# Per-engine instruction lists for the second and the fourth layer of a four-layer transformer kernel

## The diff under test

The second layer's projection chunks come in the order q0, k0, v0, q1, k1, v1, and three engines get lists of their own (`PE_1`, `ACT_1`, `DVE_1`), which also cover the chunks that were written out ahead of `HEADS_1`. The fourth layer is turned into four lists (`PE_3`, `ACT_3`, `DVE_3`, `POOL_3`) that begin after the first projection chunk. There the head squares get a place of their own in `reg` instead of the shared `tmp`, the statistics get columns of their own, the power step of the latent heads is one for q and one for k instead of one for both, a drain of a transposed block goes to the engine whose list names it rather than by the parity of its number, and the two banks of a gate chunk are copied by ScalarE and VectorE instead of by ScalarE alone. Steps and operands are otherwise the same.

```diff
...
-    "w_qkv_o": ([(0, 512), (1024, 512), (512, 512), (1536, 512), (2048, 512), (2560, 512)], []),
+    "w_qkv_o": ([(0, 512), (1024, 512), (2048, 512), (512, 512), (1536, 512), (2560, 512)], []),
...
-BANK.update({DENSE["w_qkv_o"] + c: bank for c, bank in enumerate((2, 0, 2, 0, 2, 2))})
+BANK.update({DENSE["w_qkv_o"] + c: bank for c, bank in enumerate((2, 0, 2, 2, 2, 2))})
...
-HEADS_1 = [("unit", 4, 0), ("S", 0), ("SC", 0), ("unit", 4, 1), ("fill", 6), ("fill", 7), ("S", 1), ("T", 0), ("T", 1),
-           ("SC", 1), ("unit", 4, 2), ("S", 2), ("T", 2), ("T", 3), ("SC", 2), ("unit", 4, 3), ("take", 4),
-           ("S", 3), ("PV", 0), ("T", 4), ("T", 5), ("SC", 3), ("MIX", 0), ("unit", 5, 0), ("PV", 1),
...
+PE_1 = [("unit", 1, 0), ("unit", 1, 1), ("unit", 1, 2), ("unit", 1, 3), ("unit", 2, 0), ("prep", 0), ("unit", 2, 1),
+        ("prep", 4), ("unit", 2, 2), ("S", 0), ("prep", 5), ("unit", 2, 3), ("prep", 1), ("S", 1), ("unit", 3, 0),
+        ("unit", 3, 1), ("T", 0, 0), ("unit", 3, 2), ("unit", 3, 3), ("S", 2), ("T", 0, 1), ("T", 1, 0),
+        ("unit", 4, 0), ("T", 1, 1), ("S", 3), ("unit", 4, 1), ("unit", 4, 2), ("unit", 4, 3), ("PV", 0),
+        ("T", 2, 0), ("PV", 1), ("prep", 2), ("T", 2, 1), ("unit", 5, 0), ("prep", 6), ("PV", 2), ("prep", 3),
+        ("S", 4), ("unit", 5, 1), ("T", 3, 0), ("S", 5), ("prep", 7), ("T", 3, 1), ("unit", 5, 2), ("T", 4, 0),
+        ("S", 6), ("T", 4, 1), ("unit", 5, 3), ("T", 5, 0), ("S", 7), ("PV", 3), ("T", 5, 1), ("PV", 4), ("T", 6, 0),
+        ("out", 0, 0), ("T", 6, 1), ("PV", 5), ("T", 7, 0), ("T", 7, 1), ("out", 0, 1), ("PV", 6), ("PV", 7),
+        ("out", 0, 2), ("out", 0, 3)]
...
+ACT_1 = [("hi", 2, 0), ("hi", 2, 1), ("hi", 2, 2), ("take", 0), ("hi", 2, 3), ("hi", 3, 0), ("hi", 3, 1),
+         ("take", 1), ("D", 4), ("D", 0), ("hi", 3, 2), ("hi", 3, 3), ("E", 0, 0), ("hi", 4, 0), ("take", 2),
+         ("E", 0, 1), ("hi", 4, 1), ("E", 1, 0), ("C", 0, 0), ("hi", 4, 2), ("E", 1, 1), ("hi", 4, 3), ("take", 3),
...
+DVE_1 = [("lo", 2, 0), ("lo", 2, 1), ("take", 0), ("lo", 2, 2), ("ROT", 0), ("take", 1), ("ROT", 1), ("lo", 2, 3),
+         ("lo", 3, 0), ("lo", 3, 1), ("X", 0, 0), ("lo", 3, 2), ("X", 0, 1), ("take", 2), ("D", 5), ("D", 1),
+         ("lo", 3, 3), ("X", 1, 0), ("SC", 0, 0), ("lo", 4, 0), ("lo", 4, 1), ("SC", 0, 1), ("X", 1, 1),
...
+PE_3 = [("unit", 1, 0), ("unit", 1, 1), ("unit", 1, 2), ("unit", 1, 3), ("unit", 2, 0), ("F", 0), ("unit", 2, 1),
+        ("unit", 2, 2), ("unit", 2, 3), ("F", 1), ("unit", 3, 0), ("unit", 3, 1), ("prep", 0), ("prep", 1),
+        ("unit", 4, 0), ("prep", 2), ("unit", 5, 0), ("S", 0), ("unit", 5, 1), ("unit", 5, 2), ("S", 1),
+        ("unit", 5, 3), ("prep", 3), ("T", 0, 0), ("unit", 6, 0), ("unit", 6, 1), ("S", 2), ("T", 0, 1),
+        ("unit", 6, 2), ("T", 1, 0), ("unit", 6, 3), ("T", 1, 1), ("PV", 0), ("S", 3), ("prep", 4), ("unit", 7, 0),
+        ("T", 2, 0), ("PV", 1), ("prep", 8), ("prep", 5), ("unit", 7, 1), ("prep", 9), ("T", 2, 1), ("S", 4),
+        ("unit", 7, 2), ("PV", 2), ("T", 3, 0), ("T", 3, 1), ("S", 5), ("prep", 6), ("PV", 3), ("T", 4, 0),
+        ("unit", 7, 3), ("prep", 10), ("T", 4, 1), ("ODSUM",), ("prep", 7), ("prep", 11), ("S", 6), ("T", 5, 0),
+        ("PV", 4), ("OF",), ("T", 5, 1), ("S", 7), ("PV", 5), ("out", 0, 0), ("T", 6, 0), ("T", 6, 1), ("out", 0, 1),
+        ("T", 7, 0), ("T", 7, 1), ("PV", 6), ("PV", 7), ("out", 0, 2), ("out", 0, 3)]
...
+ACT_3 = [("take", 0), ("LAMX",), ("hi", 2, 0), ("hi", 2, 1), ("hi", 2, 2), ("hi", 2, 3), ("hi", 3, 0), ("hi", 3, 1),
+         ("take", 1), ("hi", 4, 0), ("SQ", "qd"), ("LH", 0), ("hi", 5, 0), ("hi", 5, 1), ("hi", 5, 2), ("take", 2),
+         ("SQ", "kd"), ("LH", 1), ("hi", 5, 3), ("take", 3), ("hi", 6, 0), ("hi", 6, 1), ("hi", 6, 2), ("D", 0),
+         ("take", 4), ("SQ", "qc"), ("D", 2), ("E", 0, 0), ("E", 0, 1), ("hi", 6, 3), ("E", 1, 0), ("take", 5),
+         ("SQ", "kc"), ("C", 0, 0), ("E", 1, 1), ("hi", 7, 0), ("C", 0, 1), ("E", 2, 0), ("E", 2, 1), ("hi", 7, 1),
...
+DVE_3 = [("take", 0), ("LAMD",), ("GT",), ("LS",), ("lo", 2, 0), ("lo", 2, 1), ("lo", 2, 2), ("lo", 2, 3),
+         ("lo", 3, 0), ("LAMS",), ("LSC",), ("take", 1), ("lo", 3, 1), ("lo", 4, 0), ("RED", "qd"), ("LL", 0),
+         ("lo", 5, 0), ("lo", 5, 1), ("SCL", "qd"), ("take", 2), ("ROT", "qd"), ("RED", "kd"), ("lo", 5, 2),
+         ("LL", 1), ("take", 3), ("SCL", "kd"), ("ROT", "kd"), ("take", 4), ("KCAT",), ("RED", "qc"), ("lo", 5, 3),
+         ("X", 0, 0), ("X", 0, 1), ("lo", 6, 0), ("D", 1), ("SC", 0, 0), ("SC", 0, 1), ("SCL", "qc"), ("X", 1, 0),
+         ("lo", 6, 1), ("take", 5), ("lo", 6, 2), ("D", 3), ("X", 1, 1), ("lo", 6, 3), ("SC", 1, 0), ("RED", "kc"),
...
+POOL_3 = [("POW", "lora"), ("POW", "qd"), ("POW", "kd"), ("POW", "qc"), ("POW", "kc"), ("ODP",), ("ODG",)]
...
+    lora_ss, lora_rs = small[:, 248:252], small[:, 252:256]
...
+    SQ_3 = {"qd": (16, 1024, HD), "kd": (20, 1024, HD), "qc": (8, 1536, MLA_D), "kc": (16, 1536, MLA_D)}
+    AT_3 = {"qd": 0, "kd": 16, "qc": 32, "kc": 48}
+
+    def squares_of(name):
+
+        b, n, w = SQ_3[name]
+        flat = reg[:, b:b + n // T, :].rearrange("p b t -> p (b t)")
+        return flat.rearrange("p (t h d) -> p t h d", t=NT, d=w)
...
-        power("lora", hrs[:, 0:4], hss[:, 0:4], 4)
-        power("qd", hrs[:, 4:20], hss[:, 4:20], 16)
-        power("kd", hrs[:, 20:36], hss[:, 20:36], 16)
-        power("mla", hrs[:, 0:32], hss[:, 0:32], 32)
...
+            if what == "POW" and at[0] == "lora":
+                power("lora", lora_rs, lora_ss, 4)
+            elif what == "POW":
+                lo = AT_3[at[0]]
+                power(at[0], hrs[:, lo:lo + 16], hss[:, lo:lo + 16], 16)
...
-        for name, src in (("qc", heads(lo_q, MLA_D)), ("kc", kcat)):
-            act.wait_ge(sem(name + "_in"), 1)
-            n.activation(tmp_heads(src), src, ACT.Square).then_inc(sem(name + "_sq"), 1)
...
+        def squares_3(name):
+
+            if name == "kc":
+                act.wait_ge(sem("kcat"), 1)
+                act.wait_ge(sem("qd_ms"), 1)
+                act.wait_ge(sem("kd_ms"), 1)
+            else:
+                d = DENSE_3[{"qd": 1, "kd": 2, "qc": 3}[name]][-1]
+                for t in range(NT):
+                    act.wait_ge(acc_free[t], d + 1)
+            n.activation(squares_of(name), heads_of(name), ACT.Square).then_inc(sem(name + "_sq"), 1)
+
+        def drain_3(k):
...
+            n.activation(reg[0:rows, 2 * k:2 * k + 2, :].rearrange("p b t -> p (b t)"), ps[0:rows, TB + f % 2, :],
+                         ACT.Copy).then_inc(t_drained[f % 2], 1)
...
-        drain("prep3", range(4, 8))
-        pair_transposed(3)
...
-        mla_sum("kc", kcat, 16)
-        signal(v.tensor_scalar(hss[:, 0:32], hss[:, 0:32], 1.0 / MLA_D, EPS_2, ALU.mult, ALU.add), "mla_ms")
...
-        gate(7)
-        pe.wait_ge(sem("mla_ready"), 1)
-        transpose_blocks("prep3", range(4, 8))
-        pair_transposed(3)
-        pe.wait_ge(sem("mla_ready"), 2)
-        transpose_blocks("prep3", range(8, 9))
-        drained(FILL["prep3", 8])
-        scores("attn3", 8)
...
+            for what, *at in PE_3:
+                if what == "unit":
+                    unit_of_3(*at)
+                elif what == "F":
+                    lora_turned(at[0])
+                elif what == "prep":
+                    pe.wait_ge(sem(("qd", "kd", "qc", "qc", "kc", "kc")[at[0] // 2] + "_ready"), 1)
+                    transpose_blocks("prep3", at)
+                elif what == "S":
+                    p = at[0]
+                    if p == 0:
+                        for t in range(NT):
+                            pe.wait_ge(acc_free[t], DENSE["w_ckv_b_2"] + 2)
+                    for k in (p // 2, 2 + p // 2) if p < 4 else (p, p + 4):
+                        emptied(FILL["prep3", k])
+                    scores("attn3", 2 * p)
...
```

More of the change, by code:

```diff
@@ L1089, in _ @@
[L1089 to L1098, removed]
@@ L1109, in gate_split @@
[L1109 to L1122, removed]
@@ L1157, in _ @@
[L1157 to L1165, removed]
-        pair_exponents(6)
-        pair_transposed(5)
-        out_split(0)
-        mix_high("attn3", 9)
@@ L1179, in _ @@
+        heads_3()
         projection_out("w_out_o_2")
@@ new lines, in lora_scale @@
+        def lora_scale():
+            dve.wait_ge(sem("lora_rstd"), 1)
+            for t in range(NT):
+                for k, (lo, w, gn) in enumerate(((0, 256, "g_cq_2"), (256, 128, "g_ckv_2"))):
+                    ins = v.scalar_tensor_tensor(out=z3[:, t, lo:lo + w], in0=z3[:, t, lo:lo + w],
+                                                 scalar=lora_rs[:, 2 * t + k:2 * t + k + 1], in1=gain(gn),
+                                                 op0=ALU.mult, op1=ALU.mult)
+            signal(ins, "lora_ready")
@@ new lines, in lambda_dots, with lambda_out @@
+        def lambda_dots():
+            for k in range(2):
```

(126 more changed lines are left out.)

590 lines of the change are left out of this document (205 added, 385 removed), and 33 rows, old and new, of tables (ACT_1, ACT_3, DVE_1, DVE_3).

## The program it belongs to

```python
# second layer (odd layer of the first block); 16 heads of 64
q, k, v = split(rms_norm(x, g) @ w_qkv_o)            # 3 x 1024 columns
o = dilated_attention(rope(q), rope(k), v)           # causal, distance patterns merged
x = x + o @ w_out_o
x = x + ffn(x)                                       # 2816 hidden features

# fourth layer (odd layer of the second block)
cq, ckv, kpe, qd, kd, vd, gate = split(rmsnorm(x, norm) @ w_in)
q = (rmsnorm(cq, g_cq) @ w_cq_b).reshape(B, S, 8, 96)
kv = (rmsnorm(ckv, g_ckv) @ w_ckv_b).reshape(B, S, 8, 128)
qc = rmsnorm(q, gq_c); kc = rmsnorm(concat(kv[..., :64], kpe), gk_c)   # last 32 columns rotated
oc = attend_blocks(qc, kc, kv[..., 64:], 96 ** -0.5)
qd, kd = rmsnorm(qd, gq_d), rmsnorm(kd, gk_d)        # 4 heads x 2 x 64, first 16 rotated
od = diff_attend_blocks(qd1, qd2, kd1, kd2, vd, lam, 64 ** -0.5)   # softmax1 - lam * softmax2
od = rmsnorm(od, g_sub_d) * (1 - lam_init)
x = x + (concat(oc, od) * silu(gate)) @ w_out
```

## Where the time went without the edit

| measure | value |
|---|---|
| median of three runs | 948.06 us (945.24 to 948.93) |
| profiled execution, its own time | 945.42 us |
| its span in the trace | 943.5 us |
| TensorE matmul busy | 893.7 us (95%) |
| TensorE weight loads busy | 761.3 us (81%) |
| VectorE busy | 626.1 us (66%) |
| ScalarE busy | 493.3 us (52%) |
| GpSimd busy | 76.6 us (8%) |

### Its profile

One profiled execution on the slowest core, in us unless ns is written; L12 is line 12 of the kernel. 1 busy time (PEld: TensorE's weight loads), 2 busy tenths in 40 slices (PEclk: granted clock), 3 DMA queues, 4 the chain that ended last, 5 costly groups with the idle time before them and its releaser, 6 DMA issues. The chain is left out here.

```text
span 943.5 us, 14626 instructions
## 1 busy us (share of the span) xinstructions
PE 893.7 (95%) x5540; PEld 761.3 (81%) x5540; DVE 626.1 (66%) x1152; ACT 493.3 (52%) x915; POOL 76.6 (8%) x87
## 2 busy tenths in 40 slices
PE   4999999999999999899999999998999899889788
PEld 3867679999988788667899999886789678679666
DVE  4788986555564578876655556446798777887563
ACT  4456855545454344774544445334656755445651
POOL 3000000000000000000000000004580000220010
PEclk9999999999999999999999999998999999989999
DMA  8764044655666575324555566656744145534101
GB/s 331 205 203 155 24 135 154 184 185 182 193 219 191 158 227 181 113 90 123 190 179 180 183 189 232 193 151 189 247 135 135 62 128 184 152 98 130 46 1 45
DMA packets 96789, 148.71 MB, mean 158 GB/s; under 512 B 6272, under 2 KB 59680, under 8 KB 96592
## 3 DMA queue, kind: packets, MB, share of 16 engines
q1 hardware_dynamic: 94512, 140.50, 47.2%
q10 hardware_dynamic: 1296, 4.87, 1.5%
q0 software_dynamic: 912, 2.41, 1.0%
HBM read 146.71 MB, written 1.05 MB: 157 GB/s over the span
## 5 line engine op out<-in xcount | busy, mean ns | idle before, releaser
L1205 DVE TENSOR_TENSOR w_lo<-w_raw,w_hi 128x1024 fp32r<-128x1024 f32 (+1 forms) x261 | 309.8, 1207 | 123.2 <-ACT w_hi L743 118.7
L743 ACT ACTIVATE w_hi<-w_raw 128x1024 fp32r<-128x1024 f32 (+1 forms) x261 | 266.4, 1040 | 139.6 <-DMA w_raw<-in_w_gate_up 53.2
L1995 PE MATMUL ps<-w_hi,hT_lo 128*128 128x512 f32 (+3 forms) x448 | 176.2, 393 | 9.9 <-DVE w_lo L1205 4.7
L1995 PE MATMUL ps<-hT_hi,w_lo 128*128 128x256 f32 x640 | 181.4, 283 | 0.0
L1996 PE MATMUL ps<-hT_hi,w_hi 128*128 128x256 f32 x640 | 181.1, 283 | 0.0
L1997 PE MATMUL ps<-hT_lo,w_hi 128*128 128x256 f32 x640 | 181.1, 283 | 0.0
L1997 PE MATMUL ps<-w_lo,hT_hi 128*128 128x512 f32 (+3 forms) x448 | 171.2, 382 | 0.0
L1996 PE MATMUL ps<-w_hi,hT_hi 128*128 128x512 f32 (+3 forms) x448 | 170.9, 381 | 0.0
L1995 PEld LDWEIGHTS ps<-hT_hi,w_lo 128*128 128x128 f32 x640 | 122.9, 192 | 0.4 <-DVE w_lo L1205 0.4
L1996 PEld LDWEIGHTS ps<-hT_hi,w_hi 128*128 128x128 f32 x640 | 122.9, 192 | 0.0
L1997 PEld LDWEIGHTS ps<-hT_lo,w_hi 128*128 128x128 f32 x640 | 122.9, 192 | 0.0
(11 more groups left out here) (234 smaller groups left out, 1208.3 us busy)
## 6 DMA issues: line engine op xcount, KB each, us to landing
w_raw<-in_w_gate_up SPq DMA_DIRECT2D x176, 256.0 KB, 4.4
w_raw<-in_w_down SPq DMA_DIRECT2D x44, 512.0 KB, 3.6
w_raw<-in_w_in_e SPq DMA_DIRECT2D x38, 512.0 KB, 4.8
w_raw<-in_w_qkv_o SPq DMA_DIRECT2D x24, 512.0 KB, 3.7
w_raw<-in_w_in_o SPq DMA_DIRECT2D x20, 512.0 KB, 3.7
w_raw<-in_w_out_e SPq DMA_DIRECT2D x16, 512.0 KB, 3.4
w_raw<-in_w_out_o SPq DMA_DIRECT2D x16, 512.0 KB, 3.6
w_raw<-in_w_in_e SPq DMA_DIRECT2D x8, 268.0 KB, 5.0
```

Of the source, the lines that this page charges most:

```text
L743: n.activation(w_hi[:, u % RING, 0:size], w_raw[:, u % RING, 0:size], ACT.Copy).then_inc(hi_ready, 1)
L1205: v.tensor_tensor(w_lo[:, u % RING, 0:size], w_raw[:, u % RING, 0:size], w_hi[:, u % RING, 0:size].bitcast(F32), ALU.subtract).then_inc(lo ...
L1995: m.matmul(o, lhs[1], rhs[0], start=start, stop=False)
```

## A guess before measuring

The prediction took TensorE to bound the kernel; 7.8 us of fourth-layer idle time, 2.8 us of its clock loss and 1.9 us of second-layer idle time made about 12.5 us off 948.06, or 936 us, range 926 to 945.

## On the chip

The changed kernel takes 919.89 us (median of four runs, 918.05 to 921.26) where the kernel before takes 946.72 us beside it.

What follows compares the result with a forecast made beforehand.

Steps and rivals of the forecast that it cites:

- Where TensorE is bound, and where it waits: Whole kernel: TensorE busy 95% of the span; only its idle time or reduced clock around the two touched layers can be won.
- the stretch at 880 us: Fourth layer: VectorE works only 6.99 us; TensorE waits for gate copies, SILU, transposes and drains in one fixed block.
- the chain that ended last: Whole kernel: this chain is spread thinly over TensorE, given along with its 95% busy share as TensorE bounding the kernel.
- VectorE nearly sets the pace from 800 to 840 us: Fourth layer's first two poor stretches: VectorE busy 16.48 and 17.47 us; ScalarE, at 9.55 and 9.62, has room for drains.
- Half of the fourth layer's idle time: Fourth layer's five poor stretches: 15.6 us of TensorE idle time, of which half, 7.8 us, was to come back.
- A third of the clock loss: Fourth layer's five poor stretches: lower granted clock costs at most 8.4 us, of which a third, 2.8 us, returns.
- Half of the second layer's idle time: Second layer: TensorE idles 2.62 and 1.25 us at full clock; half, 1.9 us, was to come back.
- The way it might have ended slower: Both layers: VectorE's fixed list delays weight units, fourth layer's idle time grows by half, about 956 us; slower, chance 0.07.

## Looking back

### Why the prediction was wrong in size

**What made the kernel faster.** The main cause is the fourth layer's new lists, which give its steps another order: with the second layer put back as it was, the kernel still took 923.47 us. From its norm to the end the fourth layer took 164.72 us before and 144.16 us after, 20.6 of the span's 24.1 us; TensorE's idle time there fell from 19.91 to 8.37 us, and its busy time, for the same 782 matmuls, from 144.81 to 135.79 us at a mean granted clock of 0.99 in place of 0.95. The timelines of the two kernels show where the idle time came back: 3.25 us ahead of the first scores, none after; 5.8 us among the steps of the latent heads (`qc`, `kc`) and the sums of the differential ones (`qd`, `kd`), 1.7 after; 3.0 us among the last attention steps and output units, none after; 4.7 us ahead of all these, in the latent projections, the value chunk and the transposes there, 3.4 after. The 3.1 us behind the last matmuls are in both.

Which placement is worth how much is shown only in part. Undone one by one inside the lists, three of them lengthened the layer: the four units of the second gate chunk between the steps of the latent heads (10.3 us more, of which a wait of 2.28 us came from the undoing itself), the first scores ahead of the end of the value chunk (the projection of `vd`; 5.3 us more) and a power step of its own for the latent q heads (5.5 us more). All three undone together gave 158.98 us, 14.8 us more. Their waits are in part not those of the kernel before (5.33 us between the first two pairs of scores, where it has none), so these runs show that the three placements matter, and not that the old loss is made of them. The early scores also needed something that the description of the change leaves out: by the code, the value chunk is summed in PSUM banks 2 and 3 instead of 0 and 1, which the scores use.

The second layer gave another 4.3 us (118.61 to 114.29 us from norm to norm): with its part alone undone, the kernel took 923.47 us in place of 919.89.

**Where TensorE is bound, and where it waits: right.** The forecast took only idle time and lost clock around the two layers as the stake, and named the stretch at 880 us as a chain of single steps. One reading does not carry this: the chain that ended last covers only about 13% of the span in the page before (8% TensorE, 3% VectorE, 1% ScalarE, 1% issue), so that it is thin says little of the rest. The trace of the kernel before does show the chain of single steps. ScalarE's steps in the timeline view of that kernel (start, length, engine, line, operation, in brackets the idle time before it and what ended it):

```profile
879.49 1.09 ACT L1117 ACTIVATE z<-ps 128x512 f32<-128x512 f32 x2 [1.26 <-PE ps L2075]
880.59 1.28 ACT L1153 ACT_TABLE_LOAD   x1
881.88 1.91 ACT L1153 ACTIVATE z<-z 128x2048 f32<-128x2048 f32 x1
883.70 0.57 ACT L789 ACTIVATE reg<-ps 96x512 f32<-96x512 f32 x1
```

and TensorE's transposes in the same view:

```profile
880.93 0.64 PE L1974 MATMUL ps<-table,extra 128*96 128x128 f32 x4 [0.60 <-DVE reg L1254]
884.33 1.09 PE L1974 MATMUL ps<-table,extra 128*96 128x128 f32 x4 [2.76 <-ACT reg L789]
```

Gate copies, a table load, the SILU and only then the drain (883.70) that TensorE's next transposes need: 2.76 us of waiting, with no dense unit left. In the changed kernel's timeline transposes of the latent heads and their first scores follow one another, with a gate unit between them:

```profile
857.35 0.60 PE L2032 MATMUL ps<-table,extra 128*96 128x128 f32 x4
...
860.65 0.60 PE L2032 MATMUL ps<-table,hA 128*96 128x128 f32 x4
...
861.52 1.89 PE L2227 MATMUL ps<-reg 96*128 96x256 f32 x8
```

Between the first and the second of these lines TensorE works on a gate unit (its 24 matmuls are not shown), and none of the three has idle time before it. With the four gate units put back ahead of the latent heads, the kernel took 930.24 us.

That VectorE nearly sets the pace from 800 to 840 us, as the forecast had it, is half right: VectorE is as busy there after the change (16.61 and 17.66 us), and TensorE is busy 16.62 us in the first stretch but 20.00 in the second. What is left in the first is a wait of 2.75 us for the k heads, behind a power step of 3.94 us on GpSimd.

The Trainium skill says the same in general, on its page "Perfetto Trace Analysis", section "Optimization Strategy": where the most-contended engine changes over time, "performance may be improved by interleaving those regimes". This case agrees, with 10.4 us between the two placements of four gate units, some 8 us without the wait that the undoing made itself.

**Half of the fourth layer's idle time: too little.** The forecast took 15.6 us as idle in the five stretches of 20 us where TensorE is least busy, and half of it, 7.8 us, as the gain. The whole layer had 19.91 us, 3.1 of them behind the last matmuls, which stay; 11.5 us came back. The reason for taking half was that the third layer, already run from lists, still idled 2.41 us in one stretch. That stretch still idles (2.66 us), and it says nothing about the other layers: the second layer with its new lists idles 0.32 us in 114.29.

**A third of the clock loss: the largest error.** The forecast counted 2.8 us of at most 8.4 as clock that would come back. The layer's busy time fell by 9.0 us, about 6.8 of it clock by the rows' means (0.95 of 164.72 us, 0.99 of 144.16; an estimate). The step that failed was to treat the clock as a loss of its own, of which a third returns whatever becomes of the idle time. In the kernel before TensorE waited 3.25 us for its first scores, and the scores and the gate unit behind them ran slowly:

```profile
840.52 2.08 PE L2169 MATMUL ps<-reg 64*128 64x256 f32 x8 [3.25 <-DVE reg L1254]
...
843.33 0.41 PE L2072 MATMUL ps<-hT_hi,w_lo 128*128 128x256 f32 x1
...
846.52 0.28 PE L2072 MATMUL ps<-hT_hi,w_lo 128*128 128x256 f32 x1
```

The matmuls of 256 columns took 0.41 us until 846.3 and 0.28 us afterwards; eight scores took 2.08 us, and 1.13 us in the next pair. In the changed kernel the first scores start at 822.73 us, 47.5 us behind the layer's norm instead of 61.7. When 30 and 24 matmuls with no use were put into two waits of the old kernel, the clock behind them was 1.00 in place of 0.60, 0.72 and 0.66. So at these two places the clock most likely was lost because of the idle time and has to be counted with it. But clock alone bought nothing: that kernel took 944.67 us, no measurable difference, and the low clock came back later at 0.50.

Ahead of the first filler the two programs are the same, and there their traces show why clock alone buys little. The first line is from the kernel before, the second from the one with filler:

```profile
826.57 0.50 PE L1995 MATMUL ps<-w_hi,hT_lo 128*128 128x512 f32 x1 [0.81 <-DVE extra L1264]
825.32 0.50 PE L1995 MATMUL ps<-w_hi,hT_lo 128*128 128x512 f32 x1 [2.35 <-DVE extra L1264]
```

Shortly before these lines eight matmuls of 512 columns in a row took 0.63 us each in the kernel before and 0.39 to 0.50 us in the other one. Yet both wait for the same copy by VectorE and go on 47.8 us behind the layer's norm: at the low clock TensorE is busy longer and waits less (0.81 us in place of 2.35). At this place VectorE sets the pace, so slow clock and idle time change places and the sum stays.

The Trainium skill, on the page "TensorE: Matmul & The Clock Gate", section "Part 1: The HAM clock gate", says that the array's clock is set to half or full by how busy TensorE has lately been. The rows agree on the levels (0.50 is the 1.2 GHz level) and, at the two places with filler, on the order, idle first and slow afterwards. At the place just shown the waits ahead were the same in both kernels (1.54, 0.89 and 1.1 us), and the clock fell in one trace and not in the other.

**Half of the second layer's idle time: too little.** 1.9 us was taken, 4.1 us of 4.38 came back.

**The way it might have ended slower: it did not happen.** The fear was that VectorE's fixed list would put splits behind waits, so that weight units come late. None of the three waits of TensorE left in the fourth layer (2.75, 1.71 and 0.64 us) is for a weight unit. VectorE worked as long in the fourth layer as before (112.36 us, before 110.89), in a shorter time: 78% in place of 67%. Near it lies the real danger of such lists: one power step shared by the latent q and k heads made VectorE wait 2.47 us at a fixed place of its list, and the kernel took 925.66 us.

**The sum.** Forecast 7.8 + 2.8 + 1.9 = 12.5 us; measured 20.6 us in the fourth layer (11.5 idle, 9.0 busy) and 4.3 in the second, less 0.8 in the rest: 24.1 us of span. All three terms were too small, because round shares (a half, a third) were taken in place of the single waits. What stays open: how the fourth layer's 20.6 us divide among its placements, and 5.7 us of them that the three undone together do not touch; 2.2 us of the busy time that the clock's mean does not cover; the share of the chunk order in the second layer; and the squares' own place, which was not tried alone.

### What to carry to other kernels

Count idle time of the busiest engine and the slow clock behind it as one loss, and look stretch by stretch for dense work that could be moved there: four dense units of the same layer, only placed elsewhere in the list, were worth some 8 to 10 us. A slow clock cost nothing where TensorE would have waited for another engine anyway (0.81 us of waiting in place of 2.35). Look also at the place that the dense work leaves, and move the steps that hang on it: with the same units moved alone in the old program, TensorE waited 3.6 us for copies where they had lain and 3.5 us for copies behind the SILU, which came later with them, and the kernel got slower, 952.05 us. A neighbouring layer that already has lists is no measure for what lists bring to another; read the idle time of the layer itself and take out only what no order can fill, here 3.1 us at the end.

### What was not expected of the hardware

The lower clock came without one long wait, too. In the old kernel with filler, TensorE's longest wait between 881 and 892 us was 0.83 us, with short transposes, scores and one-column matmuls between the waits, and the next two 5 us slices ran at 0.50: eight scores took 3.78 us there, and 1.97 us shortly before. In the changed kernel a table load of 1.28 us on ScalarE stands on either side of the SILU of 1.91 us, so one SILU among exponents takes 4.5 us of ScalarE in all.
